# Two of the mixer's input projections as one product by Strassen's scheme in a fused decoder block

## The chip, the cores and the metric

The kernel runs on one core of a Trainium2 chip. The metric is the device time of one execution in microseconds, the median of the runs. All data is fp32 in HBM; the weights are read from there once.

## What is computed

One decoder block on 512 tokens of width 1024, in three parts, each added to the residual stream: a mixer (differential attention with 4 heads beside gated linear attention, GLA, with 4 heads), cross attention to 256 memory rows, and a mixture of 32 experts with top 4. The change touches the mixer's input projection and what the GLA half does with two of its slices:

```python
proj = h @ w_in                      # 512 x 1024 times 1024 x 3088
dq, dk_, dv_, gq, gk, gv, gr, ga = jnp.split(proj, idx, axis=-1)
o_da = diff_attention(dq, dk_, dv_, lam, positions)          # shortened
o_gla = gla_chunked(gq, gk, gv, log_a)                       # shortened
o_gla = rms_norm(o_gla, gla_norm_g) * jax.nn.silu(gr)
return jnp.concatenate([o_da, o_gla], axis=-1) @ w_out
```

gv and gr are columns 2048 to 2559 and 2560 to 3071 of the projection: each is a 512 x 1024 by 1024 x 512 product. gv is the value of the GLA, gr the input of its silu gate.

## The kernel before

All engines walk one list, `plan_steps()`; each engine takes from it, in order, what is its own, and waits on semaphores for the others. Work of an engine is therefore never taken out of turn: when the engine waits for one entry, all later entries wait behind it.

The first half of the list holds the projections q, k, g, v (128x128x512 products accumulated over k = 0..7 by `proj`, L811 to L852; in the trace one such fp32 product is two PE instructions, so a projection tile of 8 products is 16 instructions). Then come 19 attention steps, n = 0 to 18. Step n holds: scores n, combine n-1, attnT n-2 and attnV n-3, and as filler for TensorE ordinary projection tiles, cut in two ("part" and the rest) with a piece of the GLA between them. The filler is gv and gr alternately in steps 0 to 7 (one tile of 8 products a step), kx (keys of the cross attention; 256 columns) two tiles each in steps 8, 9 and 10 and one each in 11 and 12, and wo from step 13.

The path of one attention step goes through three engines. PE writes two score banks (L1060). DVE adds the mask, takes the maximum (L1693, L1694), then forms combine n-1: a scaling of `pbuf` in place (L1701) and a `scalar_tensor_tensor` of two `pbuf` halves into `abuf` (L1704). ACT takes the exponentials of scores n into `pbuf` (L1388), only after combine n-1 has read it, and then frees the two score banks. ACT also copies attnT and attnV out of PSUM (L1394, L1398), and `gla_kd` (L1403) and `gla_out` (L1407).

PSUM has 8 banks. Projection tiles take banks 0 to 3 in turn. Everything else takes banks 4 to 7 in turn (`job_at`, from L428), so a bank comes up again after four jobs, and PE waits in `begin` until its last job's reader has freed it. Counting the list off gives, for the steps that matter here: scores 3 @5,6; attnT 1 @7; attnV 0 @4; gla_out(0,0) @5; gla_state(0,0) @6; scores 4 @7,4; attnT 2 @5; attnV 1 @6; gla_out(0,1) @7; gla_state(0,1) @4; scores 5 @5,6; attnT 3 @7; attnV 2 @4; gla_scores(1,0) @5; gla_kd(1,0) @6; scores 6 @7,4; attnT 4 @5; attnV 3 @6.

A gv tile is copied out by ACT (L1350). Of a gr tile, DVE writes minus gr, clamped, to `gr_tok` (L1664) and posts `gr_neg`; ACT makes a sigmoid of it from exp, ln, exp (L1354 to L1356); DVE multiplies by the tile still in PSUM (`gr_mul`, L1668). `mix` multiplies the GLA output by `gr_tok` (L1731) and all heads by their norms (L1734).

Weights come by SyncE's DMA queue into four ring slots of 1 MB (128 x 4 x 512, four of the eight k each), two to a group of projection tiles; a slot's next load waits for the group before in it (L558). GpSimd (POOL) makes constants at the start, then waits for the last `mix` and prepares biases. In the expert part the weights of 32 experts (12 MB each) stream through eight pairs of buffers. Each of the first loads of that stream waits for a step of the cross attention or of what follows it (`load_first`, `next_pairs`), the later ones for buffers that PE has used.

Of the kernel before, what the change touches and what calls it, by code (L numbers as in the profile page):

```python
# [11 lines left out]
ACT = mybir.ActivationFunctionType  # L12
# [69 lines left out]
def plan_steps():  # L82
# [93 lines left out]
def decoder_block(nc, A, slots=SLOTS):  # L176
# [22 lines left out]
    for s in steps:  # L199
        if s[0] == "proj":  # L200
            g = (s[1], 0 if s[1] in first_col else s[2] // per_group.get(s[1], 4))
            if g not in groups:
                groups.append(g)
    DENSE = 2 * len(groups)
    UP_CHUNKS, DOWN_CHUNKS = KT, KT // 2
    PER_EXPERT = UP_CHUNKS + DOWN_CHUNKS

    with ExitStack() as ctx:
# [135 lines left out]
        def cols(n):  # L344
# [45 lines left out]
        gqk_ready, ga_ready, z_ready = sem("gqk_ready"), sem("ga_ready"), sem("z_ready")  # L390
        abs_ready, softplus_ready, expo_ready, decays_ready, gla_ready = [sem(n) for n in (
            "abs_ready", "softplus_ready", "expo_ready", "decays_ready", "gla_ready")]
        v_ready, gv_ready, gr_neg, gr_sig = sem("v_ready"), sem("gv_ready"), sem("gr_neg"), sem("gr_sig")
        kx_ready, vx_ready, qx_ready = sem("kx_ready"), sem("vx_ready"), sem("qx_ready")
        max_ready, p_ready, a_ready, aT_ready = sem("max_ready"), sem("p_ready"), sem("a_ready"), sem("aT_ready")
# [34 lines left out]
        for s in steps:  # L430
            if s[0] == "late":
                work_banks, turn["work"] = (5, 6, 7), 0
            if s[0] in ("awake", "part", "stat", "scale", "gain_loads", "memstat", "lam", "angles", "src_consts", "rope", "gla_decay", "combine", "mix", "top", "gate",
                        "gr_mul", "stat_half", "late", "select", "rows0", "onehot0"):
                continue
            for name in ([s + (k,) for k in several[s[0]]] if s[0] in several else [s]):
                kind = "proj" if s[0] == "proj" else "work"
# [81 lines left out]
        LOOP_FROM, LOOP_TURNS = 9, (NE - 11) // 3  # L519
        LOOP_TO = LOOP_FROM + 3 * LOOP_TURNS  # L520

        group_jobs = {}
        for st in steps:
            if st[0] == "proj":
# [3 lines left out]
        def _(sp_):  # L528
# [17 lines left out]
            for name, g in groups:  # L546
                for half in range(2):
                    src = A["w_in"] if name in first_col else A[square[name]]
                    c0 = first_col[name] if name in first_col else 512 * g
                    for b in x_before.get(chunk, ()):  # L550
                        sp_.dma_start(x_res[:, b, :], A["x"][0, P * b:P * b + P, :]).then_inc(x_in[b], 16)
                    if chunk == DENSE_RING:
                        small_loads()
                        load_first(0)
                    if chunk >= DENSE_RING:
                        ready(sp_, group_jobs[groups[(chunk - DENSE_RING) // 2]])
                    w = src[0].rearrange("(k p) n -> p k n", p=P)[:, 4 * half:4 * half + 4, c0:c0 + 512]
                    sp_.dma_start(ring[:, chunk % DENSE_RING, :, :], w).then_inc(dense_in[chunk % DENSE_RING], 16)  # L558
                    chunk += 1
# [68 lines left out]
        def _(g):  # L628
# [171 lines left out]
        def _(pe):  # L800
# [10 lines left out]
            def proj(s, to=KT):  # L811
# [449 lines left out]
        def _(a):  # L1261
# [23 lines left out]
            for s in steps:  # L1285
# [58 lines left out]
                elif kind == "proj" and s[1] == "g":  # L1344
                    ready(a, s)
                    act_evac(a, a.activation(gqkT[:, s[2], :], ps(s)[:, :], ACT.Copy, scale=0.125 if s[2] < 2 else 1.0), s, gqk_ready)
                elif kind == "proj" and s[1] in ("v", "gv"):
                    ready(a, s)
                    dst, done = (v_tok, v_ready) if s[1] == "v" else (gv_tok, gv_ready)
                    act_evac(a, a.activation(dst[:, s[2], :], ps(s)[:, :], ACT.Copy), s, done)  # L1350
                elif kind == "proj" and s[1] == "gr":
                    e_ = gr_tok[:, s[2], :]
                    a.wait_ge(gr_neg, s[2] + 1)
# [161 lines left out]
        def _(v):  # L1515
# [12 lines left out]
            for s in steps:  # L1528
# [102 lines left out]
                elif kind == "gla_decay":  # L1631
# [29 lines left out]
                elif kind == "proj" and s[1] == "gr":  # L1661
                    b = s[2]
                    ready(v, s)
                    v.tensor_scalar(gr_tok[:, b, :], ps(s)[:, :], -1.0, GUARD, ALU.mult, ALU.min).then_inc(gr_neg, 1)  # L1664
                elif kind == "gr_mul":
                    b, job = s[1], ("proj", "gr", s[1])
                    v.wait_ge(gr_sig, b + 1)
                    own(v.tensor_tensor(gr_tok[:, b, :], gr_tok[:, b, :], ps(job)[:, :], ALU.mult))  # L1668
                    v.sem_inc(bank_free[job_at[job][0]], 1)
# [392 lines left out]
```

## Time and profile before

| | |
|---|---|
| median of 3 runs | 1545.88 us (1542.07 to 1545.95) |
| the profiled execution | 1551.55 us, of which span 1549.8 us |
| PE busy | 1488.0 us, 96% of the span |
| DVE, ACT, POOL busy | 33%, 16%, 11% |
| granted TensorE clock over the span | 0.992 |
| bytes moved | 468 MB, most of it in the second half |

The page's 40 slices show two regimes. Up to about 500 us the PE is busy throughout, the DMA engines are mostly idle. From about 570 us the DMA engines are full (about 415 GB/s) and the PE has short waits for weights. Attention steps 0 to 18 lie between 132 and 305 us.

### The profile page before, as it was taken

How to read it: one execution, taken by the hardware profiler on the slowest of the kernel's cores; microseconds unless marked ns; L12 is line 12 of the kernel's file. 1: busy time of each engine (PE TensorE's matmuls, PEld its weight loads, DVE VectorE, ACT ScalarE, POOL GpSimd, SP SyncE). 2: the span in 40 equal slices, each digit the busy share in tenths (PEclk: the TensorE clock that was granted, in tenths of full speed). 3: DMA queues.
4: the chain of work that ended last, by engine and by line, in shares of the span. 5: the costliest groups of instructions: out<-in, count | busy, mean ns of one | idle time of the engine just before them, and what ended most of it. 6: DMA issues, size and time to landing. Idle time of an engine off the chain costs nothing.

```text
span 1549.8 us, 26956 instructions
## 1 busy us (share of the span) xinstructions
PE 1488.0 (96%) x10874; PEld 635.2 (41%) x10874; DVE 509.8 (33%) x1348; ACT 247.7 (16%) x556; POOL 174.9 (11%) x191
## 2 busy tenths in 40 slices
PE   9999999999999999988999999999999999999996
PEld 5444476545544444322334334333333333334332
DVE  3224345331124544322232222422224223232223
ACT  3023433312112111100011000110001100101002
POOL 1000000070000001111101111011110121101110
PEclk9999999999999999999999999999999999999998
DMA  6311041052153879999999999999999999999994
GB/s 249 109 54 55 1 163 55 1 181 84 54 217 136 339 297 404 414 420 412 409 420 412 412 419 404 418 415 414 420 409 421 416 420 418 413 422 419 417 388 155
DMA packets 59842, 468.31 MB, mean 302 GB/s; under 512 B 9118, under 2 KB 9218, under 8 KB 34928
## 3 DMA queue, kind: packets, MB, share of 16 engines
q1 hardware_dynamic: 48552, 443.71, 69.4%
q0 software_dynamic: 11104, 22.93, 5.6%
q8 instruction: 88, 1.44, 0.3%
q14 instruction: 26, 0.21, 0.0%
q10 hardware_dynamic: 72, 0.02, 0.0%
HBM read 454.46 MB, written 16.91 MB: 304 GB/s over the span
## 4 chain that ended last, share of the span: by engine, by line
PE 64%; DMA 31%; DVE 2%; issue 2%; ACT 1%; POOL 0%; POOLq 0%; DVEq 0%; SPq 0%; ACTq 0%
PE banks L850 25%; PE banks L910 12%; DMA arena<-in_w_up 9%; PE banks L967 8%; DMA ring<-in_w_up 7%; PE banks L934 6%; DMA x_res<-in_w_up 5%; DMA arena<-h_rows,arena 5%; DMA ring<-in_w_down 5%; PE banks L977 3%; PE banks L1148 1%; PE banks L1131 1%; PE banks L882 1%; PE banks L870 1%; PE banks L1060 1%
## 5 line engine op out<-in xcount | busy, mean ns | idle before, releaser
L910 PE MATMUL banks<-arena 128*32 128x512 f32 x1728 | 193.0, 598 | 7.3 <-DMA arena<-in_w_up 7.3
L850 PE MATMUL banks<-ring,actT 128*128 128x512 f32 x448 | 198.6, 594 | 1.0 <-DVEq L466 1.0
L1873 DVE TENSOR_SCALAR tokA<-banks 64x512 f32<-64x512 f32 x64 | 43.7, 683 | 384.3 <-PE banks L910 377.2
L910 PE MATMUL banks<-ring,arena 128*32 128x512 f32 x1344 | 149.0, 593 | 1.2 <-DMA ring<-in_w_up 1.2
L736 POOL DMA_INDIRECT arena<-h_rows,arena x31 | 33.0, 1065 | 814.6 <-DVE arena L1844 789.7
L850 PEld LDWEIGHTS banks<-ring,actT 128*128 128x128 f32 x448 | 83.0, 191 | 93.8 <-issue 91.4
L910 PEld LDWEIGHTS banks<-arena 128*32 128x32 f32 x1728 | 54.1, 110 | 129.2 <-issue 115.9
L1447 ACT ACTIVATE tokA<-tokA 128x512 f32<-128x512 f32 x32 | 20.2, 630 | 486.0 <-DVE tokA L1873 486.0
L967 PE MATMUL banks<-ring,arena 128*32 128x512 f32 x768 | 95.0, 601 | 2.9 <-DMA ring<-in_w_down 2.9
L967 PE MATMUL banks<-arena 128*32 128x512 f32 x704 | 85.9, 593 | 3.2 <-DMA arena<-in_w_down 3.2
L934 PE MATMUL banks<-ring,arena 128*32 128x512 f32 x656 | 80.3, 597 | 4.5 <-DMA ring<-in_w_up 4.5
L850 PE MATMUL banks<-actT,ring 128*128 128x512 f32 x192 | 83.5, 593 | 0.0
L910 PEld LDWEIGHTS banks<-ring,arena 128*32 128x32 f32 x1344 | 42.6, 110 | 96.9 <-issue 93.0
L910 PE MATMUL banks<-actT,arena 128*32 128x512 f32 x624 | 69.9, 594 | 2.5 <-DMA actT<-in_w_up 2.5
L850 PE MATMUL banks<-ring,tokA 128*128 128x512 f32 x128 | 56.6, 595 | 0.0
L850 PEld LDWEIGHTS banks<-actT,ring 128*128 128x128 f32 x192 | 36.3, 190 | 45.4 <-issue 45.3
L748 POOL DMA_INDIRECT acc_rows<-arena x31 | 49.8, 1605 | 44.6 <-ACT arena L1464 35.8
L1464 ACT ACTIVATE arena<-banks,arena 128x512 f32<-128x512 f32 x31 | 21.4, 689 | 205.4 <-PE banks L967 199.0
L967 PEld LDWEIGHTS banks<-ring,arena 128*32 128x32 f32 x768 | 32.6, 110 | 47.8 <-issue 25.9
L967 PEld LDWEIGHTS banks<-arena 128*32 128x32 f32 x704 | 30.6, 110 | 46.1 <-issue 20.7
L1874 DVE TENSOR_SCALAR tokA<-banks 64x512 f32<-64x512 f32 x64 | 44.4, 694 | 2.0
L1454 ACT ACTIVATE arena<-banks 128x512 f32<-128x512 f32 x32 | 19.2, 599 | 159.1 <-PE banks L882 159.1
(377 smaller groups left out, 1738.0 us busy)
## 6 DMA issues: line engine op xcount, KB each, us to landing
arena<-in_w_up SPq DMA_DIRECT2D x50, 2048.0 KB
ring<-in_w_up SPq DMA_DIRECT2D x48, 2048.0 KB, 35.2
ring<-in_w_down SPq DMA_DIRECT2D x24, 2048.0 KB, 35.6
arena<-in_w_down SPq DMA_DIRECT2D x22, 2048.0 KB
x_res<-in_w_up SPq DMA_DIRECT2D x15, 2048.0 KB
actT<-in_w_up SPq DMA_DIRECT2D x15, 2048.0 KB
x_res<-in_w_down SPq DMA_DIRECT2D x9, 2048.0 KB
actT<-in_w_down SPq DMA_DIRECT2D x8, 2048.0 KB
```

The source lines that it names most:

```text
L736: g.indirect_dma_start(out=xgA[:, :], out_offset=None, in_=h_rows, in_offset=bass.IndirectOffsetOnAxis(ap=idxA_next[:, :], axis=0), bounds ...
L748: g.indirect_dma_start(out=acc_rows, in_=yA[:, :], out_offset=bass.IndirectOffsetOnAxis(ap=idxA_cur[:, :], axis=0), in_offset=None, bounds ...
L850: mm = pe.matmul(o, lhsT, rhs, start=(k == 0), stop=(k == KT - 1))
L910: mm = pe.matmul(bank[g][32 * t:32 * t + 32, :], lhsT, w[:, 512 * t:512 * t + 512], start=False, stop=(k == KT - 1))
L934: mm = pe.matmul(bank[g][32 * t:32 * t + 32, :], lhsT, expert_chunk(q, o + k)[:, 512 * t:512 * t + 512], start=False, stop=False)
L967: mm = pe.matmul(bank[3][rr:rr + 32, :], hTA[:, k % 4, g, k // 4, :], w[:, 512 * t:512 * t + 512], start=False, stop=(k == KT - 1))
L977: mm = pe.matmul(bank[4][rr:rr + 32, :], hTB[:, k % 4, k // 4, :], w[:, 512 * t:512 * t + 512], start=(k == 1), stop=(k >= KT - 2))
L1447: a.activation(sigA, gluA, ACT.Sigmoid, scale=ALPHA).then_inc(sigA_ready, 1)
L1454: a.activation(hTA.rearrange("p i g h n -> p (i g h n)"), bank[5][:, :], ACT.Copy).then_inc(hTA_ready, 1)
L1464: a.activation(y_last if r.n == LAST else yA, bank[3][:, :], ACT.Copy, scale=gateA_tab[:, bass.ds(r.times(1), 1)]).then_inc(yA_ready, 1)
L1873: v.tensor_scalar(gluA[64 * g:64 * g + 64, :], bank[g][0:64, :], LIMIT, None, ALU.min).then_inc(gluA_ready, 1)
L1874: own_moe(v.tensor_scalar(linA[64 * g:64 * g + 64, :], bank[g][64:128, :], LIMIT, -LIMIT, ALU.min, ALU.max))
```

## The change

gv and gr become one product C = A B, A the 512 x 1024 activations, B the 1024 x 1024 weights of both. A and B are cut into quarters; Winograd's form of Strassen's scheme makes the four quarters of C from seven block products (P1 to P7 of 256 x 512 by 512 x 512) in place of eight. Each block product is 2 tiles of 4 products ("wino" q, t), one block product to each attention step 0 to 6, in the order P1, P2, P6, P5, P3, P7, P4. The 4 sums of quarters of A (each 128 x 1024 elements in SBUF) and the 4 of quarters of B (128 x 2048) are made by GpSimd; the products are added up by DVE out of PSUM. The sigmoid's argument is written to a separate buffer in `tokA`, so gr_mul has both inputs in SBUF. kx moves one step forward: two tiles in steps 7 and 8, one in each of 9 to 12.

```diff
-    extra = {n: proj("gr" if n % 2 else "gv", n // 2) for n in range(8)}
-    extra[8] = proj("kx", 0, 1)
-    extra[9] = proj("kx", 2, 3)
-    extra[10] = proj("kx", 4, 5)
+    extra = {n: [("wino", q, 0), ("wino", q, 1)] for n, q in enumerate((1, 2, 6, 5, 3, 7, 4))}
+    extra[7] = proj("kx", 0, 1)
+    extra[8] = proj("kx", 2, 3)
+    extra[9] = proj("kx", 4)
+    extra[10] = proj("kx", 5)
...
-        if n % 2 == 0 and 2 <= n <= 8:
-            steps.append(("gr_mul", n // 2 - 1))
+        if n in (7, 8):
+            steps += [("gr_mul", 2 * n - 14), ("gr_mul", 2 * n - 13)]
...
-        elif n in (8, 9, 10):
+        elif n <= 10:
             steps += extra[n][:1] + pair + extra[n][1:]
```

SyncE, the loads of the four kx chunks:

```diff
-                    if chunk >= DENSE_RING:
+                    if GV0 + DENSE_RING <= chunk < GV0 + 2 * DENSE_RING:
+                        early = chunk < GV0 + DENSE_RING + 2
+                        ready(sp_, ("wino", 2 if early else 3, 1))
+                        sp_.wait_ge(quad_sums, 2 if early else 3)
+                    elif chunk >= DENSE_RING:
```

GpSimd (`made` waits for the instruction's own end):

```diff
+            ready(g, ("qkT", 1, 3))
+            g.wait_ge(actT_lo["mix"], NB)
+            g.wait_ge(actT_hi["mix"], NB)
+            made(g.tensor_tensor(s_sums[1], rows_quad(2, 1), rows_quad(2, 2), ALU.add))
+            made(g.tensor_tensor(s_sums[2], s_sums[1], rows_quad(1, 1), ALU.subtract))
+            quad_in(g, 1, 1)
+            quad_in(g, 1, 2)
+            made(g.tensor_tensor(t_sums[1], quad(1, 2), quad(1, 1), ALU.subtract))
+            quad_in(g, 2, 2)
+            g.tensor_tensor(t_sums[2], quad(2, 2), t_sums[1], ALU.subtract).then_inc(quad_sums, 1)
+            quad_in(g, 2, 1)
+            ready(g, ("wino", 6, 1))
+            g.wait_ge(quad_sums, 1)
+            made(g.tensor_tensor(s_sums[4], rows_quad(1, 2), s_sums[2], ALU.subtract))
+            g.tensor_tensor(t_sums[4], quad(2, 1), t_sums[2], ALU.subtract).then_inc(quad_sums, 1)
+            ready(g, ("wino", 5, 1))
+            made(g.tensor_tensor(s_sums[3], rows_quad(1, 1), rows_quad(2, 1), ALU.subtract))
+            g.tensor_tensor(t_sums[3], quad(2, 2), quad(1, 2), ALU.subtract).then_inc(quad_sums, 1)
```

TensorE and ScalarE:

```diff
+                if q > 2:
+                    pe.wait_ge(quad_sums, {6: 1, 5: 1, 3: 2, 4: 2, 7: 3}[q])
+                begin(pe, s)
+                for k in range(KT // 2):
+                    mm = pe.matmul(ps(s)[:, :], a_[:, k, P * t:P * t + P], b_[:, k, :], start=(k == 0), stop=(k == KT // 2 - 1))
+                finish(mm, s)
...
+                elif kind == "wino" and s[1] == 1:
+                    ready(a, s)
+                    act_evac(a, a.activation(gv_tok[:, 2 + s[2], :], ps(s)[:, :], ACT.Copy), s, p1_ready)
+                elif kind == "wino" and s[1] in (3, 7):
+                    b = s[2] + (2 if s[1] == 7 else 0)
+                    e_ = gr_e[:, b, :]
+                    a.wait_ge(gr_neg, b + 1)
                     own(a.activation(e_, e_, ACT.Exp))
                     own(a.activation(e_, e_, ACT.Ln, bias=ones[:, 0:1]))
                     a.activation(e_, e_, ACT.Exp, scale=-1.0).then_inc(gr_sig, 1)
```

VectorE:

```diff
+                elif kind == "wino" and s[1] != 1:
+                    q, t = s[1], s[2]
                     ready(v, s)
+                    u_, w_ = gv_tok[:, 2 + t, :], gr_tok[:, 2 + t, :]
+                    if q == 2:
+                        v.wait_ge(p1_ready, t + 1)
+                        dve_evac(v, v.tensor_tensor(gv_tok[:, t, :], ps(s)[:, :], u_, ALU.add), s, gv_ready)
+                    elif q == 4:
+                        dve_evac(v, v.tensor_tensor(u_, ps(s)[:, :], u_, ALU.add), s, gv_ready)
+                    else:
+                        if q == 7:
+                            v.tensor_tensor(w_, ps(s)[:, :], w_, ALU.add)
+                        dst, src = {6: (u_, u_), 7: (u_, u_), 5: (w_, u_), 3: (gr_tok[:, t, :], w_)}[q]
+                        own(v.tensor_tensor(dst, ps(s)[:, :], src, ALU.add))
+                        v.sem_inc(bank_free[job_at[s][0]], 1)
+                    if q in (3, 7) and t == 1:
+                        for b in ((2, 3) if q == 7 else (0, 1)):
+                            v.tensor_scalar(gr_e[:, b, :], gr_tok[:, b, :], -1.0, GUARD, ALU.mult, ALU.min).then_inc(gr_neg, 1)
```

## Rows read from the trace of the kernel before

**Rows 1.** The page: span; busy time, share of the span and instructions of PE.

```profile
span 1549.8 us, 26956 instructions
...
PE 1488.0 (96%) x10874; PEld 635.2 (41%) x10874; DVE 509.8 (33%) x1348; ACT 247.7 (16%) x556; POOL 174.9 (11%) x191
```

**Rows 2.** Stretches: length, busy by engine (instructions), clock, DMA share, GB/s.

```profile
150.00:200.00 50.00, 49.77 (x161) 23.89 (x160) 18.77 (x54) 21.55 (x70) 0.00 (x0) 1.00 0.11 40
...
700.00:900.00 200.00, 188.25 (x1786) 67.20 (x1782) 57.93 (x154) 19.09 (x31) 24.30 (x19) 1.00 1.01 412
```

**Rows 3.** Timeline of PE, steps 0, 3, 4: start, duration, instructions.

```profile
132.56 7.13 PE L850 MATMUL banks<-ring,actT 128*128 128x512 f32 x16
...
157.10 0.49 PE L1060 MATMUL banks<-arena 64*128 64x128 f32 x4
...
161.35 0.61 PE L1102 MATMUL banks<-arena,gsc 128*128 128x128 f32 x4
...
170.21 0.61 PE L1102 MATMUL banks<-arena,gsc 128*128 128x128 f32 x4
```

**Rows 4.** Timeline of SP, the load of gr's weights.

```profile
132.24 0.92 SPq L558 DMA_DIRECT2D ring<-in_w_in  x2
```

**Rows 5.** A stretch of 1 us, columns as in rows 2: that load ends.

```profile
139.00:140.00 1.00, 1.00 (x6) 0.30 (x4) 0.00 (x0) 0.27 (x1) 0.00 (x0) 1.00 0.47 174
```

**Rows 6.** Timeline of POOL, its two-input operations.

```profile
320.79 6.00 POOL L693 TENSOR_TENSOR arena<-arena 96x3072 f32<-96x3072 f32 x1
...
332.83 6.33 POOL L696 TENSOR_TENSOR arena<-arena 32x3072 f32<-32x3072 f32 x1
```

**Rows 7.** Timeline of DVE beside the first of them.

```profile
321.84 0.69 DVE L1686 TENSOR_TENSOR x_res<-x_res,banks 128x512 f32<-128x512 f32 x1 [4.10 <-PE banks L850]
322.78 4.57 DVE L1555 TENSOR_SCALAR tokA<-x_res,small 128x1024 f32<-128x1024 f32 x1 [0.25 <-DVE x_res L1686]
```

**Rows 8.** Line 1555 over the kernel: ns min/median/max.

```profile
L1555 DVE TENSOR_SCALAR tokA<-x_res,small x8: 752/754/4569, 6.4 to 331.5; 128x1024 f32<-128x1024 f32 x8
```

**Rows 9.** Timeline of DVE: step 3's combine, a gr tile's argument, step 10's mix.

```profile
158.89 0.35 DVE L1701 TENSOR_SCALAR pbuf<-pbuf,small 128x128 f32<-128x128 f32 x1
159.27 0.35 DVE L1704 SCALAR_TENSOR_TENSOR abuf<-pbuf,small 128x128 f32<-128x128 f32 x1
...
165.86 0.69 DVE L1664 TENSOR_SCALAR arena<-banks 128x512 f32<-128x512 f32 x1 [2.82 <-PE banks L850]
...
231.46 1.23 DVE L1734 TENSOR_TENSOR tokA<-tokA,small 128x1024 f32<-128x1024 f32 x1
```

**Rows 10.** Timeline of ACT: step 2's sigmoid, step 3's exponential and gla_out.

```profile
149.16 0.63 ACT L1354 ACTIVATE arena<-arena 128x512 f32<-128x512 f32 x1 [3.88 <-DVE arena L1664]
...
150.58 0.63 ACT L1356 ACTIVATE arena<-arena 128x512 f32<-128x512 f32 x1
...
159.72 0.37 ACT L1388 ACTIVATE pbuf<-banks,small 128x128 f32<-128x128 f32 x1 [1.92 <-DVE abuf L1704]
...
162.33 0.39 ACT L1407 ACTIVATE tokA<-banks 128x256 f32<-128x256 f32 x1
```

**Rows 11.** Timeline of PE: beginnings of steps 9 and 10, one kx tile.

```profile
214.60 0.92 PE L1060 MATMUL banks<-arena 64*128 64x384 f32 x4
...
216.17 3.62 PE L850 MATMUL banks<-arena,ring 128*128 128x256 f32 x16
...
224.39 0.92 PE L1060 MATMUL banks<-arena 64*128 64x384 f32 x4
```

**Rows 12.** Timeline of PE: two waits in the expert part.

```profile
836.24 0.63 PE L870 MATMUL banks<-ident,arena 128*128 128x128 f32 x4 [2.90 <-DMA arena<-h_rows,arena]
...
932.24 0.63 PE L870 MATMUL banks<-ident,arena 128*128 128x128 f32 x4 [1.93 <-DMA arena<-h_rows,arena]
```

**Rows 13.** Stretches behind these waits, columns as in rows 2.

```profile
838.00:839.00 1.00, 1.00 (x16) 0.55 (x10) 0.97 (x3) 0.00 (x0) 0.00 (x0) 1.00 1.08 401
...
934.00:937.00 3.00, 3.00 (x20) 1.35 (x16) 2.94 (x9) 0.00 (x0) 0.00 (x0) 0.50 1.04 381
```

More of the change, by code:

```diff
@@ L203, in decoder_block @@
                 groups.append(g)
+        elif s == ("wino", 1, 0):
+            groups += [("gv", 0), ("gr", 0)]
     DENSE = 2 * len(groups)
@@ L304, in decoder_block @@
         half_rows, pick31, y_last = pbuf[:, 0, :], aT[:, 1, :], aT[:, 0, :]
+        t_sums = {}
+        t_sums[1] = t_sums[3] = kxT.rearrange("p k n -> p (k n)").rearrange("p (k n) -> p k n", k=KT // 2)
+        t_sums[2] = t_sums[4] = vx.rearrange("p b n -> p (b n)").rearrange("p (k n) -> p k n", k=KT // 2)
+        s_sums = {}
+        s_sums[2] = s_sums[4] = tokA[:, 2, :].rearrange("p (k n) -> p k n", k=KT // 2)
+        s_sums[1] = s_sums[3] = tokA[:, 3, :].rearrange("p (k n) -> p k n", k=KT // 2)
+        gr_e = tokA[:, 2:4, :].rearrange("p b n -> p (b n)").rearrange("p (b n) -> p b n", b=NB)
         hT = arena[:, at_kx - 2 * D:at_kx].rearrange("p (b k n) -> p b k n", b=2, k=KT)
@@ L392, in decoder_block @@
             "abs_ready", "softplus_ready", "expo_ready", "decays_ready", "gla_ready")]
+        quad_sums, p1_ready = sem("quad_sums"), sem("p1_ready")
         v_ready, gv_ready, gr_neg, gr_sig = sem("v_ready"), sem("gv_ready"), sem("gr_neg"), sem("gr_sig")
@@ L436, in decoder_block @@
             for name in ([s + (k,) for k in several[s[0]]] if s[0] in several else [s]):
-                kind = "proj" if s[0] == "proj" else "work"
+                kind = "proj" if s[0] in ("proj", "wino") else "work"
                 b = turn[kind] % 4 if kind == "proj" else work_banks[turn[kind] % len(work_banks)]
@@ L520, in decoder_block, with quad, quad_in, rows_quad @@
         LOOP_TO = LOOP_FROM + 3 * LOOP_TURNS
+        GV0 = 2 * groups.index(("gv", 0))
+        assert GV0 % DENSE_RING == 0
+        quad_slot = {(1, 1): 0, (2, 1): 1, (1, 2): 2, (2, 2): 3}
+        def quad(i, j):
+            return ring[:, quad_slot[(i, j)], :, :]
+        def quad_in(eng, i, j):
+            eng.wait_ge(dense_in[quad_slot[(i, j)]], 16 * (GV0 // DENSE_RING + 1))
+        def rows_quad(i, j):
+            return actT[:, 4 * (j - 1):4 * j, 2 * P * (i - 1):2 * P * i]
         group_jobs = {}
@@ L852, in proj, with wino @@
                     finish(mm, s)
+            def wino(s):
+                q, t = s[1], s[2]
+                if s == ("wino", 1, 0):
+                    chunk[0] += 4
+                a_ = {1: rows_quad(1, 1), 2: rows_quad(1, 2), 4: rows_quad(2, 2), 6: s_sums[2], 5: s_sums[1], 3: s_sums[4], 7: s_sums[3]}[q]
+                b_ = {1: quad(1, 1), 2: quad(2, 1), 3: quad(2, 2), 6: t_sums[2], 5: t_sums[1], 7: t_sums[3], 4: t_sums[4]}[q]
+                if q < 4:
+                    quad_in(pe, *{1: (1, 1), 2: (2, 1), 3: (2, 2)}[q])
+                if q > 2:
[4 more added lines that the diff above has]
+                finish(mm, s)
             def index(r):
@@ L993, in _ @@
                         awake(s[1], job_at[("proj", s[2], s[3])][0])
+                elif kind == "wino":
+                    wino(s)
                 elif kind == "proj":
@@ L1346, in _ @@
                     act_evac(a, a.activation(gqkT[:, s[2], :], ps(s)[:, :], ACT.Copy, scale=0.125 if s[2] < 2 else 1.0), s, gqk_ready)
-                elif kind == "proj" and s[1] in ("v", "gv"):
+                elif kind == "proj" and s[1] == "v":
                     ready(a, s)
[L1349 to L1353, printed above, removed]
+                    act_evac(a, a.activation(v_tok[:, s[2], :], ps(s)[:, :], ACT.Copy), s, v_ready)
+                elif kind == "wino" and s[1] == 1:
[5 more added lines that the diff above has]
+                    a.wait_ge(gr_neg, b + 1)
                     own(a.activation(e_, e_, ACT.Exp))
@@ L1660, in _ @@
                     v.sem_inc(gla_ready, 1)
-                elif kind == "proj" and s[1] == "gr":
-                    b = s[2]
+                elif kind == "wino" and s[1] != 1:
+                    q, t = s[1], s[2]
                     ready(v, s)
-                    v.tensor_scalar(gr_tok[:, b, :], ps(s)[:, :], -1.0, GUARD, ALU.mult, ALU.min).then_inc(gr_neg, 1)
+                    u_, w_ = gv_tok[:, 2 + t, :], gr_tok[:, 2 + t, :]
[13 more added lines that the diff above has]
+                            v.tensor_scalar(gr_e[:, b, :], gr_tok[:, b, :], -1.0, GUARD, ALU.mult, ALU.min).then_inc(gr_neg, 1)
                 elif kind == "gr_mul":
-                    b, job = s[1], ("proj", "gr", s[1])
+                    b = s[1]
                     v.wait_ge(gr_sig, b + 1)
-                    own(v.tensor_tensor(gr_tok[:, b, :], gr_tok[:, b, :], ps(job)[:, :], ALU.mult))
-                    v.sem_inc(bank_free[job_at[job][0]], 1)
+                    own(v.tensor_tensor(gr_tok[:, b, :], gr_tok[:, b, :], gr_e[:, b, :], ALU.mult))
                 elif kind == "memstat":
```

## The prediction

> **What bounds the kernel now.** I read the page first. PE is busy for 1488.0 of 1549.8 us [rows 1], but that covers two regimes, which the stretches show. At 150 to 200 us PE is busy 49.77 of 50 us and the DMA share is 0.11; at 700 to 900 us the DMA share is 1.01 at 412 GB/s and PE waits 12 of 200 us [rows 2]. The change lies in the first regime. The expert stream lies in the second, but each of its first loads is released by a step of PE's list after the attention, so it starts earlier or later by what the attention gains or loses. I count 1 to 1. The chain of waits from 100 to 330 us is PE almost alone: what PE saves is saved, and every wait put in PE's way is paid in full.
>
> Then the timeline, for how near the other engines are. In step 3 ACT's exponential starts at 159.72 [rows 10]; it frees bank 5 some 0.6 us later (its 0.37 and a read of the accumulator), and PE needs bank 5 for gla_out(0,0) at 161.35 [rows 3]. That is 1 us of slack in a step of 8.7 us. The exponential itself waited for combine 2, whose last instruction starts at 159.27 [rows 9].
>
> **What is removed.** A tile of 8 products takes 7.13 us [rows 3]. gv and gr were 8 tiles, now 14 half tiles: 64 products become 56, so one tile's time goes, 7.1 us. The cadence of steps 0 to 6 stays (7.1 us of filler each), step 7 gets the kx pair that step 8 had.
>
> **The sums on GpSimd.** 3072 elements took 6.00 and 6.33 us [rows 6], 2 ns each: 2048 elements 4.0 to 4.2 us, 1024 elements 2.0. First use: gr's weights are asked for at 132.24 [rows 4] and are in before 140 [rows 5]; they arrive in order, the first half about 138. T1 138.2 to 142.2, T2 to 146.6. PE wants P6 after steps 0 and 1, whose content has the same length as before, at 149.1. No wait, 2.5 us to spare. T4 and T3 end at 163.3 and, below, 175.8, each before its product. S1 and S2 run at 105 to 109 beside tile v, for nothing. The Trainium skill ("GPSIMD Engine Reference", Elementwise — side-by-side cycle accounting) gives 4497 ns for 2048 elements, above my row; by it T2 ends at 147.7, still in time, and each stall below grows by 0.5 us.
>
> **What these sums do to DVE.** At 322.78 a `tensor_scalar` from SBUF to SBUF took 4.57 us [rows 7], where this line's median is 0.754 [rows 8]. It ended at 327.35; GpSimd's 6.00 us operation ended at 326.79 [rows 6]. The `tensor_tensor` at 321.84 with one input in PSUM took its usual 0.69 beside the same operation [rows 7]. So a DVE scaling in SBUF waits until GpSimd's running operation ends; one with an input in PSUM does not. Of the new DVE work all tile sums read PSUM: free of this. L1701 of every combine is exactly the kind that waits, and exponential, banks and PE are queued behind it. Three bursts:
>
> - T1, T2 (to 146.6) over combine 0, wanted at 141.4. Its exponential comes at 147 instead of 142.3; PE next needs those banks at 148.3. Cost 0.
> - S4, T4. They start when P6 is done, 157.2: S4 to 159.2, T4 159.3 to 163.3. DVE's new sum of P6 (0.69 and its own wait, about 0.9, [rows 9] for the size) puts scores 3 back to 158.1, so L1701 is wanted at 159.5, just inside T4. It ends 163.65, combine 164.05, exponential frees bank 5 at 164.7 and bank 6 at 165.4. PE wanted gla_out at 161.35 and gla_state 0.5 later: 3.8 us lost.
> - S3, T3, when P5 is done (now 169.7): T3 171.8 to 175.8. L1701 wanted at 172.2. Exponential 176.6, bank 7 free at 177.25, wanted at 174.2; bank 4 0.3 after its turn: 3.4 us lost.
>
> If L1701 slipped in ahead of T4 or T3, its `scalar_tensor_tensor` would come next, and no row of this trace shows whether two SBUF inputs wait. The skill ("SBUF — State Buffer", Who interferes with whom) says that they do, against an instruction of GpSimd that reads SBUF. By it the loss stays whatever the order; without it either stall can shrink to nothing. No run here shows it. Bounds of both stalls: 0 and 8.5.
>
> **ACT's new wait.** At its entry for P3, first half, ACT waits for `gr_neg`, which DVE posts only after P3's second half, at the end of step 4 (E). Behind it in ACT's queue is gla_out(0,1), whose bank 7 is the next for attnT 3. DVE: sum 0.69, own wait 0.25, argument 0.43 from SBUF: E+1.5; ACT: the three functions from 149.16 to 151.21 [rows 10], 2.05: E+3.65; gla_out 1.2 (its first part 0.39, [rows 10]): E+4.9. PE wants bank 7 at E+0.65: 4.3 us lost. The same at P7: sums of two tiles, argument, sigmoid, then gla_kd(1,0) in bank 6, which attnV 3 takes: 4.8 less 0.95, 3.9 us lost. Before, `gr_neg` was posted at the gr tile itself and each sigmoid ran with nothing behind. Lower bound 0 for none (if I mistook the order), no upper beyond 9.
>
> **Thinner steps 9 and 10.** A step lasted 9.8 us there [rows 11], and one kx tile of 3.62 goes from each: 6.3. DVE's part of a step is about 4 us and ACT's ends at 6.9, so step 9 fits. Step 10 has mix 0, whose last instruction started 7.1 us after the step did and takes 1.23 [rows 9, 11]. With the step 3.6 shorter, it runs into step 11, kx's copy and gla_scores' copy follow, and attnT 9 waits for the latter's bank: 0.3 and 2.4 us lost, bounds 0 and 4. gr_mul in steps 7 and 8 (4 of 0.69) finds 10 us steps: 0.
>
> **TensorE's clock.** The four long stalls last 3.4 to 4.3 us. After a wait of 1.93 us the granted clock was 0.50 soon after, its lower level of 1.2 GHz; after one of 2.90 it stayed 1.00, 2.4 GHz [rows 12, 13]. It was low for the 3 us of its row and a little beside it: 1.6 us of work lost each time. I take two of four: 3.2, bounds 0 and 7.
>
> **The sum.** -7.1 + 3.8 + 3.4 + 4.3 + 3.9 + 2.7 + 3.2 = +14.2. The profiled execution would go from 1551.55 to 1565.7; that one lay 5.7 over the median, so the median goes from 1545.88 to 1560.
>
> **Rivals.**
> 1. The gain arrives whole: the waits find slack that I don't see. 1545.9 - 7.1 = 1538.8. For it: DVE is busy 19 and ACT 22 of 50 us [rows 2]. Against: order, not load, makes these waits. With partial losses up to 1541. Chance 0.08.
> 2. GpSimd doesn't hold combine where it matters (L1701 comes between two sums and the second instruction doesn't wait), the rest as above, with at most one clock fall: -7.1 + 8.2 + 2.7 + 0 to 1.6 = +4 to +5: 1550. This is the slower side's mild form and straddles the bound. Chance 0.2, half of it within 0.3%.
> 3. ACT's wait costs nothing, GpSimd's does: -7.1 + 7.2 + 2.7 + 1.6 = +4.4: 1550. Against: the queue order is plain in the list. Chance 0.07.
> 4. Clock low after each stall and sums at 4.5 us: 1560 + 3.8 + 2 = 1566. Chance 0.12.
> 5. My forecast, 1554 to 1564: 0.53.
>
> The range, 1548 to 1566, leaves out rival 1 and the mild end of 2 and 3. Differences below 0.3%, 4.6 us, are about what a measurement of this kernel can't tell from none. Faster by more than that 0.08, within 0.13 (half of rivals 2 and 3), slower 0.79.
>
> **What the profile after would show.** PE: one tile's L850 time less; waits before L1102 of 3 to 4 us in steps 3 and 4, before attnT (L1067's place) in 5 and attnV in 6, a shorter one in step 11. DVE: L1701 up to 4 us long in steps 1, 3 and 4, tile sums at 0.69. ACT: exp, ln, exp of a tile only after DVE's argument, gla_out behind. POOL: eight operations of 2 and 4 us. I am wrong if POOL's sums take well under 4 us or L1701 stays at 0.35, if PE's waits in steps 5 and 6 are under 1 us, or if a wait before P6 shows that the weights or T2 came late.

## The result, and the profile after

The changed kernel takes 1566.93 us (1564.33 to 1568.68, 4 runs) against 1544.16 us for the kernel before beside it (1542.07 to 1545.95, 4 runs): ratio 1.0140, 95% interval 1.0118 to 1.0161. It is 1.4% slower. The two medians lie 22.8 us apart; the ratio, which isn't formed from these two medians, gives 21.6 us. Forecast was +14.2. The page of its profiled execution (1566.68 us), to be read beside [rows 1], with the 40 slices of PE and of its clock:

```profile
span 1564.9 us, 26964 instructions
...
PE 1495.3 (96%) x10858; PEld 648.7 (41%) x10858; DVE 530.9 (34%) x1362; ACT 246.1 (16%) x554; POOL 202.6 (13%) x199
...
PE   9999799999999999989999999999999999999997
...
PEclk9999899999999899999999999999999999999999
```

PE has 16 instructions fewer and is busy for 7 us more: a hole in the fifth slice, and a lower clock in the same slice and in the fourteenth. The timeline of PE in the changed kernel (start, duration, instructions, idle time before them) shows the hole:

```profile
158.09 3.60 PE L913 MATMUL banks<-arena,tokA 128*128 128x512 f32 x8
165.31 0.68 PE L1166 MATMUL banks<-arena,gsc 128*128 128x128 f32 x4 [3.62 <-ACTq L476]
...
167.00 4.75 PE L913 MATMUL banks<-arena,tokA 128*128 128x512 f32 x8
...
179.87 1.20 PE L1166 MATMUL banks<-arena,gsc 128*128 128x128 f32 x4 [3.56 <-ACTq L476]
...
181.71 4.23 PE L913 MATMUL banks<-ring,tokA 128*128 128x512 f32 x8
...
190.59 0.45 PE L1131 MATMUL banks<-ident,abuf 128*128 128x128 f32 x1 [4.01 <-ACTq L1478]
...
191.27 6.26 PE L913 MATMUL banks<-arena,tokA 128*128 128x512 f32 x8
...
206.53 0.46 PE L1139 MATMUL banks<-arena,aT 128*128 128x128 f32 x2 [3.33 <-ACTq L476]
206.82 5.29 PE L913 MATMUL banks<-arena,actT 128*128 128x512 f32 x8
...
269.96 1.58 PE L1124 MATMUL banks<-arena 64*128 64x512 f32 x4
```

There are four waits for a bank, before gla_out(0,0), gla_out(0,1), attnT 3 and attnV 3. Behind each of them eight instructions that take 3.60 us at full clock take 4.23 to 6.26. The last row is the beginning of step 13; in the kernel before it is this one:

```profile
251.00 1.58 PE L1060 MATMUL banks<-arena 64*128 64x512 f32 x4
```

Step 0 begins at 132.12, so steps 0 to 12 take 137.84 us; in the kernel before they take 118.86 (132.14 to 251.00). They are 18.98 us longer here. PE's idle time in them is 16.2 us against 0.6. I use this length below. It is steadier than the run's time: a second profile of the kernel before gives 118.87. With long waits it is less steady: the changed kernel and e9_banks below, which have the same steps, differ by 0.94.

The next rows are of GpSimd and DVE in the changed kernel: first GpSimd's sums, then DVE's work around the combine of steps 1, 3 and 4 (L1781 and L1784 here are L1701 and L1704 of the kernel before), with two tile sums (L1741):

```profile
137.92 4.51 POOL L719 TENSOR_TENSOR arena<-ring 128x2048 f32<-128x2048 f32 x1 [27.83 <-DMA ring<-in_w_in]
142.50 4.50 POOL L721 TENSOR_TENSOR arena<-ring,arena 128x2048 f32<-128x2048 f32 x1
157.49 2.36 POOL L725 TENSOR_TENSOR tokA<-actT,tokA 128x1024 f32<-128x1024 f32 x1 [10.48 <-PE banks L913]
159.92 4.50 POOL L726 TENSOR_TENSOR arena<-ring,arena 128x2048 f32<-128x2048 f32 x1
171.84 2.35 POOL L728 TENSOR_TENSOR tokA<-actT 128x1024 f32<-128x1024 f32 x1 [7.42 <-PE banks L913]
174.27 4.59 POOL L729 TENSOR_TENSOR arena<-ring 128x2048 f32<-128x2048 f32 x1
```

```profile
141.40 1.11 DVE L1781 TENSOR_SCALAR pbuf<-pbuf,small 128x128 f32<-128x128 f32 x1
142.54 4.61 DVE L1784 SCALAR_TENSOR_TENSOR abuf<-pbuf,small 128x128 f32<-128x128 f32 x1
...
157.39 0.69 DVE L1741 TENSOR_TENSOR arena<-banks,arena 128x512 f32<-128x512 f32 x1 [2.70 <-PE banks L913]
...
159.49 0.43 DVE L1781 TENSOR_SCALAR pbuf<-pbuf,small 128x128 f32<-128x128 f32 x1
159.96 4.61 DVE L1784 SCALAR_TENSOR_TENSOR abuf<-pbuf,small 128x128 f32<-128x128 f32 x1
...
171.79 0.69 DVE L1741 TENSOR_TENSOR arena<-banks,arena 128x512 f32<-128x512 f32 x1 [3.94 <-PE banks L913]
...
174.17 0.35 DVE L1781 TENSOR_SCALAR pbuf<-pbuf,small 128x128 f32<-128x128 f32 x1
174.55 4.47 DVE L1784 SCALAR_TENSOR_TENSOR abuf<-pbuf,small 128x128 f32<-128x128 f32 x1
```

An instruction of 0.35 us [rows 9] takes 4.61, 4.61 and 4.47 us, and ends each time within 0.2 us of GpSimd's sum. The tile sums of L1741, with an input in PSUM, run beside GpSimd's sums of 157.49 and 171.84 and keep their 0.69. ACT, in step 5, has its sigmoid in front of gla_out(0,1), whose bank attnT 3 waits for until 190.59:

```profile
187.28 0.63 ACT L1421 ACTIVATE tokA<-tokA 128x512 f32<-128x512 f32 x1 [5.17 <-DVE tokA L1745]
...
189.23 0.37 ACT L1474 ACTIVATE tokA<-banks 128x256 f32<-128x256 f32 x1
```

### The profile page after: what moved, and what is told of

Same layout as the page of the kernel before. It is cut to its first block, busy times and chain, and to the rows that moved or that the text cites. A ratio compares the mean times of both kernels' runs of the same rounds, so it can differ in the third digit from the quotient of the medians.

```text
span 1564.9 us, 26964 instructions
## 1 busy us (share of the span) xinstructions
PE 1495.3 (96%) x10858; PEld 648.7 (41%) x10858; DVE 530.9 (34%) x1362; ACT 246.1 (16%) x554; POOL 202.6 (13%) x199
## 4 chain that ended last, share of the span: by engine, by line
PE 68%; DMA 26%; DVE 3%; issue 2%; ACT 1%; POOL 0%; POOLq 0%; DVEq 0%; ACTq 0%; SPq 0%
PE banks L897 21%; PE banks L972 14%; DMA arena<-in_w_up 9%; PE banks L1029 9%; DMA ring<-in_w_up 7%; PE banks L996 6%; DMA arena<-h_rows,arena 5%; PE banks L1039 3%; PE banks L913 3%; DMA x_res<-in_w_up 2%; DMA ring<-in_w_down 2%; PE banks L1212 1%; PE banks L932 1%; PE banks L1195 1%; PE banks L944 1%
## 5 line engine op out<-in xcount | busy, mean ns | idle before, releaser
L897 PE MATMUL banks<-ring,actT 128*128 128x512 f32 x320 | 141.0, 595 | 1.0 <-DVEq L477 1.0
L1514 ACT ACTIVATE tokA<-tokA 128x512 f32<-128x512 f32 x32 | 20.2, 630 | 485.4 <-DVE tokA L1953 485.4
L897 PEld LDWEIGHTS banks<-ring,actT 128*128 128x128 f32 x320 | 59.4, 190 | 69.9 <-issue 67.9
```

Of the source, the lines that this page charges most:

```text
L897: mm = pe.matmul(o, lhsT, rhs, start=(k == 0), stop=(k == KT - 1))
L1514: a.activation(sigA, gluA, ACT.Sigmoid, scale=ALPHA).then_inc(sigA_ready, 1)
```

## The experiments

All edits are against the changed kernel unless said otherwise. "Steps" is the length of steps 0 to 12 from PE's timeline; "gather" is the time from GpSimd's last store of h_rows (the token rows that the experts read) to its first indirect gather of them, which the last experiments need. Each ratio is against executions of the kernel before taken beside the run, with medians of 1544.16 (changed), 1546.81 (e1 to e4), 1544.12 (e0, e5 to e7) and 1545.66 us (e8 to e10). So the ratios can be compared with each other, and the medians of different groups can't.

| run | steps, us | gather, us | median, us | ratio to before (95%) |
|---|---|---|---|---|
| before | 118.86 | 24.52 | 1544.16 | 1 |
| changed | 137.84 | 28.64 | 1566.93 | 1.0140 (1.0118 to 1.0161) |
| e0_before | 118.87 | 24.53 | 1546.08 | 1.0002 (0.9988 to 1.0015) |
| e1_sigmoid_later | 127.66 | 28.55 | 1555.89 | 1.0062 (1.0041 to 1.0083) |
| e2_small_sums | 128.07 | 28.57 | 1558.50 | 1.0086 (1.0057 to 1.0114) |
| e3_fill | 130.32 | 28.64 | 1556.56 | 1.0077 (1.0048 to 1.0107) |
| e4_before_sums | 128.13 | 24.51 | 1556.39 | 1.0074 (1.0047 to 1.0101) |
| e5_both | 116.74 | 28.56 | 1546.80 | 1.0019 (1.0004 to 1.0033) |
| e6_both_kx | 114.69 | 30.14 | 1543.67 | 0.9987 (0.9972 to 1.0002) |
| e7_kx | 136.08 | 25.78 | 1564.60 | 1.0113 (1.0085 to 1.0142) |
| e8_all_and_banks | 114.34 | 24.53 | 1541.34 | 0.9969 (0.9956 to 0.9981) |
| e9_banks | 138.78 | 24.51 | 1562.10 | 1.0110 (1.0084 to 1.0135) |
| e10_before_banks | 118.86 | 30.04 | 1549.02 | 1.0016 (1.0000 to 1.0032) |

**ACT's order.** The sigmoids get entries of their own at the end of steps 5 to 8, gr_mul follows one step later:

```diff
-        if n in (7, 8):
-            steps += [("gr_mul", 2 * n - 14), ("gr_mul", 2 * n - 13)]
+        if 6 <= n <= 9:
+            steps.append(("gr_mul", n - 6))
...
+        if 5 <= n <= 8:
+            steps.append(("gr_sigmoid", n - 5))
...
-                elif kind == "wino" and s[1] in (3, 7):
-                    b = s[2] + (2 if s[1] == 7 else 0)
+                elif kind == "gr_sigmoid":
+                    b = s[1]
```

> The changed kernel with one thing moved: ACT's entries for the four sigmoids come at the end of steps 5, 6, 7 and 8 (one each) and gr_mul one step behind each, so that ACT no longer waits for gr_neg with gla_out(0,1) and gla_kd(1,0) behind it. My theory (ACT's order of work costs its own share): PE's waits of 4.01 us before attnT 3 and 3.33 us before attnV 3 go, and with them two of the four falls of the clock; step 13 begins 10 to 12 us earlier than the 269.96 of the changed kernel, time 1555 to 1558 us. Rival (GpSimd's hold on DVE is the cause of all four waits and ACT's wait only shows it): these two waits stay or come back elsewhere, less than 2 us gained.

The steps are 10.2 us shorter. PE's timeline of this run has the first two waits as they were, and 0.31 and 0.81 us in steps 5 and 6 in place of 4.01 and 3.33:

```profile
165.31 1.19 PE L1168 MATMUL banks<-arena,gsc 128*128 128x128 f32 x4 [3.62 <-ACTq L478]
...
180.60 0.94 PE L1168 MATMUL banks<-arena,gsc 128*128 128x128 f32 x4 [3.57 <-ACTq L478]
...
191.80 1.00 PE L1150 MATMUL banks<-arena 64*128 64x128 f32 x4 [0.31 <-ACTq L478]
...
201.96 1.00 PE L1150 MATMUL banks<-arena 64*128 64x128 f32 x4 [0.81 <-ACTq L478]
```

So ACT's wait is a cost of its own. Of the 10.2 us, 6.2 are idle time of PE (7.3 less 1.1); the other 3.9 are PE's rows getting shorter, and from 190 us on the clock is 1.00 in this run. The rival falls.

**GpSimd's hold, by cutting the sums.** The second and third pair in pieces of 256 elements:

```diff
-            made(g.tensor_tensor(s_sums[4], rows_quad(1, 2), s_sums[2], ALU.subtract))
-            g.tensor_tensor(t_sums[4], quad(2, 1), t_sums[2], ALU.subtract).then_inc(quad_sums, 1)
+            for k in range(4):
+                made(g.tensor_tensor(s_sums[4][:, k, :], rows_quad(1, 2)[:, k, :], s_sums[2][:, k, :], ALU.subtract))
+            for k in range(8):
+                c = slice(256 * (k % 2), 256 * (k % 2) + 256)
+                made(g.tensor_tensor(t_sums[4][:, k // 2, c], quad(2, 1)[:, k // 2, c], t_sums[2][:, k // 2, c], ALU.subtract))
+            g.sem_inc(quad_sums, 1)
```

> The changed kernel with GpSimd's second and third pair of sums (S4, T4 and S3, T3) cut into pieces of 256 elements, 12 instructions in place of 2, each waiting for the one before. GpSimd does the same work and a little more. Theory (a DVE instruction waits until GpSimd's running one ends): the longest L1781 or L1784 in steps 3 and 4 falls from 4.6 to about 1 us, PE's waits of 3.62 and 3.56 us before gla_out go to under 0.5, and two falls of the clock with them; step 13 begins 8 to 11 us earlier, time 1556 to 1559. Rival (the two engines share the traffic, so that the whole burst slows DVE however it is cut): the waits stay within 1 us of what they were, no gain.

GpSimd now needs 6.34 us for eight pieces, where one sum took 4.50, and the steps are 9.8 us shorter. GpSimd's, then DVE's timeline of this run:

```profile
160.79 6.34 POOL L729 TENSOR_TENSOR arena<-ring,arena 128x256 f32<-128x256 f32 x8
```

```profile
160.03 0.83 DVE L1792 SCALAR_TENSOR_TENSOR abuf<-pbuf,small 128x128 f32<-128x128 f32 x1
...
168.82 0.90 DVE L1789 TENSOR_SCALAR pbuf<-pbuf,small 128x128 f32<-128x128 f32 x1
169.76 0.84 DVE L1792 SCALAR_TENSOR_TENSOR abuf<-pbuf,small 128x128 f32<-128x128 f32 x1
```

The same sums in more time cost DVE half a microsecond an instruction: it waits for the piece that runs, and the two engines don't share the traffic of the whole burst. PE's wait of 3.62 is gone and that of 3.56 is 0.48; the two behind ACT's sigmoids stay at 4.01 and 3.34.

**GpSimd's hold alone, on the kernel before.**

```diff
+            src = kxT.rearrange("p k n -> p (k n)")
+            dst = vx.rearrange("p b n -> p (b n)")
+            for job in (("proj", "gv", 1), ("proj", "gr", 1)):
+                ready(g, job)
+                made(g.tensor_tensor(dst[:, 0:D], src[:, 0:D], src[:, D:2 * D], ALU.add))
+                made(g.tensor_tensor(dst, src, src, ALU.add))
+                g.sem_inc(extra_sums, 1)
```

> The kernel before, all its work unchanged, plus on GpSimd alone two pairs of additions of the changed kernel's sizes (1024 and 2048 elements, into a buffer that is free), begun when the tiles of step 2 and of step 3 are done; DVE and ACT wait for them only at their first kx and vx copies. Theory (GpSimd's hold is enough by itself): L1704 up to 4.6 us long in steps 3 and 4, PE waits about 3 us before gla_out in both, two falls of the clock; 8 to 11 us slower than before, 1552 to 1555. Rival (it needs the changed kernel's extra DVE sums to become late): within 2 us of before.

The steps are 9.3 us longer though nobody uses these sums. In this run's timelines of DVE and of PE:

```profile
160.23 3.71 DVE L1715 SCALAR_TENSOR_TENSOR abuf<-pbuf,small 128x128 f32<-128x128 f32 x1
```

```profile
164.68 1.13 PE L1111 MATMUL banks<-arena,gsc 128*128 128x128 f32 x4 [2.67 <-ACTq L466]
...
178.03 0.85 PE L1111 MATMUL banks<-arena,gsc 128*128 128x128 f32 x4 [2.57 <-ACTq L466]
```

There are waits of 5.2 us in two places (5.5 with one of 0.26 behind), which is all of PE's added idle time. The other 3.8 us are in PE's rows, at a granted clock of 0.97 over the steps. The median, 1556.39, lies above the expected 1552 to 1555, but the kernel before beside it had 1546.81: 9.6 us slower by the medians and 11.4 by the ratio, where 8 to 11 were expected. The rival falls.

**The clock.** Products that nobody reads, in front of the four waits, in the bank that the next projection tile takes:

```diff
+                stalled = {("gla_out", 0, 0): (("wino", 5, 1), 12), ("gla_out", 0, 1): (("wino", 3, 1), 12),
+                           ("attnT", 3): (("wino", 7, 0), 14), ("attnV", 3): (("wino", 4, 0), 11)}
+                if s in stalled:
+                    begin(pe, stalled[s][0])
+                    awake(stalled[s][1], job_at[stalled[s][0]][0])
```

> The changed kernel with products of the identity by itself (24, 24, 28 and 22 instructions, results overwritten) put into PE's list in front of the four places where it waits. They fill the waits and remove none. Theory (each wait also brings the clock down, 7 us in all by the stretched products behind the waits, where I had 3.2 in the sum): granted clock 1.00 from 160 to 215 us, step 13 begins 5 to 7 us earlier, time 1560 to 1562. Rival (the low clock costs nothing of its own, since the next wait ends by another engine's time): step 13 within 1.5 us of before, time 1565 to 1568.

The stretch 160 to 218 us in the changed kernel, and then in this run (length, busy by engine, clock, DMA share, GB/s):

```profile
160.00:218.00 58.00, 43.33 (x114) 20.13 (x114) 26.45 (x45) 18.37 (x56) 11.37 (x3) 0.85 0.21 73
```

```profile
160.00:218.00 58.00, 54.24 (x247) 34.13 (x246) 30.79 (x56) 21.67 (x69) 11.23 (x3) 1.00 0.21 73
```

The granted clock is 1.00 in this stretch, the steps are 7.5 us shorter, and gla_out(0,0) starts at 165.16 where it started at 165.31: the first wait ends when it did. Of each wait 0.7 to 1.0 us is left behind the added products. So the low clock cost 7.5 us of its own, and it followed four waits of four. Both expected figures were too small: 5 to 7 us in the steps, and 1560 to 1562 us, where 1556.56 was measured. By the ratio the run gains 9.7 us, 2 more than the steps show; with intervals of 0.2 to 0.3% I make nothing of that.

**kx's tiles, and both repairs together.**

```diff
-    extra[7] = proj("kx", 0, 1)
-    extra[8] = proj("kx", 2, 3)
-    extra[9] = proj("kx", 4)
-    extra[10] = proj("kx", 5)
+    extra[7] = proj("kx", 0)
+    extra[8] = proj("kx", 1)
+    extra[9] = proj("kx", 2, 3)
+    extra[10] = proj("kx", 4, 5)
```

> The edits of e1_sigmoid_later and e2_small_sums together: all 56 products, all sums, no long wait left. Theory (the waits are separate costs and the saved 7.1 us are real on PE): of 19.0 us that step 13 began later than before, 7.5 + 8.0 us of waits in steps 3 to 6 go and with them the 7.5 us of low clock; left are -7.1 for the products, 2.1 for the thin steps 10 and 11 and about 1 to 2 of short waits: step 13 begins 3 to 4 us earlier than before's 251.0, time 3 to 4 us under before, ratio 0.998. Rival (the saving was never there, since GpSimd's sums hold PE or DVE in other ways): step 13 at 251 or later, ratio 1.000 or above.

> As e5_both, and kx's tiles spread otherwise: one in steps 7 and 8, two in 9 and 10, so that steps 9 and 10 are as long as in the kernel before and steps 7 and 8, which also hold a gla_out, lose one. Theory (mix 0 needs a long step 10): the waits in steps 10 and 11 go and none appears in 7 and 8; step 13 begins 5 to 7 us earlier than before's 251.0, ratio 0.996. Rival (any step with one tile is too thin): the same 2 us are lost in step 8 or 9 instead, step 13 as in e5_both.

> The changed kernel with kx's tiles spread as in e6_both_kx and nothing else. Theory: the wait of 0.94 us before attnT 9 and the stretched score products of steps 10 and 11 go; step 13 begins about 2 us earlier than 269.96, time 1564 to 1565. Rival (GpSimd's and ACT's delays leave DVE behind, so that steps 7 and 8 need their length): unchanged or later.

Steps: 116.74, 114.69 and 136.08. The two repairs together save 21.1, a little more than the sum of each (10.2 and 9.8); the steps end 2.1 us shorter than before. Spreading kx saves 2.05 in one pair and 1.76 in the other; counted from the beginning of step 7, where the edit sets in, it is 2.3 in both. But the expected figures were missed. The steps gained 2.1 and 4.2 us on the kernel before, where 3 to 4 and 5 to 7 were expected. In time e5_both is 0.19% slower than before where 0.2% faster was expected, and e6_both_kx, expected at 0.996, can't be told from the kernel before. The attention had gained 4.2 us and the whole next to nothing.

> The kernel before, unchanged, as a second profile of it. Its first profiled execution took 1551.55 us, 5.7 over the median. Theory (that one was slow in the expert part only): step 13 begins at 251.0 within 0.3 us again, while the span is 3 to 7 us shorter, ratio 1.000. Rival (the attention part varies from run to run): step 13 elsewhere by over 1 us.

This showed that the attention part of this kernel doesn't vary (118.87 against 118.86), so the loss lay behind it. Its profiled execution took 1546.47 us, 5 less than the first of the same kernel.

**Behind step 18.** The rows of GpSimd, side by side, show where. From its last store of h_rows to the first gather the kernel before takes 24.52 us, the changed one and e5 28.6, e6 30.1 and e7 25.8. PE's timeline there (L1173 is `select` 0, the first product that picks rows for the experts, L1018 the transposes of nT 3), before:

```profile
505.54 2.02 PE L1173 MATMUL banks<-arena,actT 128*128 128x96 f32 x16 [0.95 <-DVEq L465]
508.14 0.66 PE L1018 MATMUL banks<-ident,actT 128*128 128x128 f32 x4 [0.58 <-DVE actT L1549]
```

and changed:

```profile
523.40 2.00 PE L1237 MATMUL banks<-arena,actT 128*128 128x96 f32 x16
527.10 0.66 PE L1082 MATMUL banks<-ident,actT 128*128 128x128 f32 x4 [1.69 <-DVE actT L1616]
528.08 1.12 PE L1082 MATMUL banks<-ident,actT 128*128 128x128 f32 x4 [0.32 <-DVE actT L1616]
```

The wait before select 0 is gone, and what was 0.95 and 0.58 is now one wait of 1.69, behind which four products take 1.12 us in place of 0.66. Stretches of the changed kernel:

```profile
529.00:532.00 3.00, 3.00 (x28) 2.47 (x26) 0.78 (x4) 0.60 (x1) 0.37 (x1) 0.50 0.96 389
532.00:535.00 3.00, 3.00 (x18) 2.95 (x15) 0.39 (x2) 0.28 (x1) 0.00 (x0) 0.50 0.35 141
535.00:538.00 3.00, 3.00 (x19) 2.99 (x19) 1.27 (x7) 0.21 (x1) 0.00 (x0) 0.51 0.89 262
```

The granted clock is 0.50 there, the lower level of 1.2 GHz. My explanation is the count of tiles. Projection tiles take banks 0 to 3 in turn; eight gv and gr tiles bring the turn back to 0, fourteen half tiles leave it at 2. Every later tile then has another bank, the last one (co 7) bank 1 and not 3, so select 0, which takes bank 3, no longer waits for its copy. One edit, which moves the turn on by two, tests this on three kernels: it puts the turn right in two of them and wrong in the kernel before.

```diff
+                if name == ("proj", "kx", 0):
+                    turn[kind] += 2
```

> The kernel before with nothing but the turn of banks shifted by two from the first kx tile on, as the changed kernel has it. Theory: PE starts select 0 without its 0.95 us wait and then waits 1.70 us in one piece before nT 3; the clock falls, first gather 28 to 30 us behind the last h_rows; 3 to 5 us slower than before, ratio 1.002 to 1.003. Rival: no difference.

> The changed kernel with only the turn of banks put right in this way. Theory: step 13 begins at 269.96 within 0.3 us, first gather 24.5 us behind the last h_rows in place of 28.6, time 1562 to 1563. Rival (the fall behind step 18 comes with the lateness of everything and not with the banks): 28.6 stays, 1566.

> e6_both_kx with one line more: the turn of projection tiles over banks 0 to 3 skips two at the first kx tile, so that from there on every tile has the bank that it has in the kernel before (14 half tiles leave the turn at 2 where 8 tiles left it at 0). Theory: select 0 then waits for bank 3 as before, the wait before nT 3 is cut in two (0.95 and 0.58 us in place of 1.70), the clock doesn't fall there, and the first gather follows the last h_rows by 24.5 us in place of 30.1; 4 to 6 us faster than e6_both_kx, 1538 to 1540, ratio to before 0.996. Rival (the fall comes from elsewhere, or the expert part takes the time back): 24.5 isn't reached, or the time stays at 1543.

GpSimd's last store and first gather in e10_before_banks, then PE's wait there:

```profile
509.78 0.53 POOL L730 DMA_DIRECT2D h_rows<-actT  x1 [15.51 <-DVE actT L1551]
...
539.82 1.10 POOL L738 DMA_INDIRECT arena<-h_rows,arena  x1 [28.99 <-DVE arena L1846]
```

```profile
508.56 0.66 PE L1020 MATMUL banks<-ident,actT 128*128 128x128 f32 x4 [1.69 <-DVE actT L1551]
```

The shift alone makes the kernel before wait 1.69 us in one piece and gather 5.5 us later. Taking it away gives 24.51 in the changed kernel and 24.53 in e8. So the late gather comes from the turn of banks.

What it costs in time is less clear. e10 comes out 0.16% slower (2.5 us), and its interval touches 1. e9 stands at 1.0110 where the changed kernel stood at 1.0140, e8 at 0.9969 where e6 stood at 0.9987 (2.8 us, where 4 to 6 were expected); in both pairs the intervals overlap. One reason why a time can move less than the gather is in the rows behind it. In the kernel before, PE waits for the gathered rows and the clock falls again; in the changed kernel that wait is absent. The rows are of the kernel before (PE, the stretch behind the wait, GpSimd's second gather), then of the changed kernel:

```profile
544.02 0.63 PE L870 MATMUL banks<-ident,arena 128*128 128x128 f32 x4 [1.98 <-DMA arena<-h_rows,arena]
...
546.00:550.00 4.00, 4.00 (x20) 3.59 (x24) 3.55 (x6) 1.12 (x2) 0.00 (x0) 0.50 0.89 373
...
559.28 1.01 POOL L736 DMA_INDIRECT arena<-h_rows,arena  x1 [22.96 <-DVE arena L1844]
```

```profile
565.05 0.66 PE L932 MATMUL banks<-ident,arena 128*128 128x128 f32 x4
...
577.59 1.01 POOL L783 DMA_INDIRECT arena<-h_rows,arena  x1 [18.21 <-DVE arena L1924]
```

e0 and e8 have this wait too (1.95 and 1.98 us); e9 and e10 don't. The second gather of e10 comes 2.1 us later than that of e0_before, counted from step 0, where its first came 5.5 us later.

e9's steps came out 0.9 longer than the changed kernel's, a miss: its four waits are the same to 0.01 us, but the clock stayed low for other lengths. e8 takes 1541.34 against 1545.66 us: 0.3% faster than the kernel before, with all 56 products and all sums, interval 0.9956 to 0.9981. Its steps are 4.5 us shorter than before, 2.6 short of the 7.1: PE is idle for 1.4 us more than before, and busy for 1.2 us more than 7.1 less, at a granted clock of 1.00.

## Why the prediction was right, and where it was not

The direction was right. 1566.93 us lies above the forecast's own 1554 to 1564 and 0.9 us above the upper end of the range, 1548 to 1566. The two points at fault are the clock term and a cost that wasn't in the sum. What came is rival 4, which I had given 0.12: the clock fell after each long wait, and the sums of 2048 elements took 4.5 us. Its figure of 1566 is near the measured one partly by luck. It adds 2 us for the longer sums, which didn't lengthen the two stalls, and lacks the turn of banks.

- *Products, -7.1.* Right as far as the runs go: PE has 16 instructions fewer, and e8, without the long waits, keeps 4.5 us of it in the steps.
- *T1 and T2 cost PE nothing.* Right to 0.2 us: P6 starts at 149.10, where the tile in its place started at 148.92. The start of T1 was put at 138.2 (137.92 measured), its length at 4.0 to 4.2, where it is 4.51. The Trainium skill ("GPSIMD Engine Reference", Elementwise — side-by-side cycle accounting) gives 4497 ns, and the trace agrees: 4.50 to 4.59 us. (The 147.7 that I worked out by it for the end of T2 is a slip: 138.2 and two such sums make 147.2. Measured was 147.00.)
- *Stalls of steps 3 and 4, 3.8 and 3.4.* Measured 3.62 and 3.56, but not by the step as written. I had L1701 caught inside T4 and T3. GpSimd's small sum began at 157.49 and took 2.36 us, not 2.0, so T4 began at 159.92. L1701's instruction went ahead of it (0.43 us), and the next one, with two SBUF inputs, was held. In step 4 everything came 2 us later than I had it (P5 was done at 171.7 and not 169.7), since the first low clock lay between, and there too the second instruction was the one held. From the rows alone this case had a lower bound of 0. The Trainium skill ("SBUF — State Buffer", Who interferes with whom) states that two SBUF inputs contend with a GpSimd instruction that reads SBUF; the trace agrees, 4.61, 4.61 and 4.47 us for 0.35. By that rule the price doesn't hang on the order, and it didn't. Rival 2, which needed the opposite, falls.
- *ACT's wait, 4.3 and 3.9.* Measured 4.01 and 3.33, with e1 as the proof that it is a cost of its own. Rival 3 falls.
- *Thin steps, 2.7.* Measured 2.1 and 1.8 by e5 against e6 and by e7, 2.3 in both if counted from step 7.
- *Clock, 3.2.* The mis-sized term: 7.5 measured, above even my upper bound of 7. I took two falls of four, from two waits in the expert part that had gone either way, at 1.6 us each. Here all four waits had one behind them, in e7 and e9 too, and they cost 1.9 us each; e3 priced them by removing them.
- *Not in the sum: the turn of banks.* I had counted off the banks 4 to 7 around the attention and not the banks 0 to 3 at the end of the list. "I count 1 to 1" for what lies behind the attention failed there. Step 13 is 18.98 us late and the first gather another 4.12, 23.1 together. That this is so near the 22.8 of the medians proves little: at the second gather 18.3 us are left against the first profile of the kernel before and 19.7 against e0_before, whose span is 20.2 us shorter than the changed kernel's.

The waits (14.5), the clock (7.5), the thin steps (2.3) and -7.1 add up to 17.2 of the 18.98. The last 1.8 us aren't waits: PE's added idle time of 15.6 us is the four waits (14.5), one of 0.94 before attnT 9 and 0.1 more. They lie in longer PE rows, and I haven't taken them apart. That the profiled execution of before lay 5.7 over its median was of its part behind the attention. The forecast of 1565.7 for the profiled one after came near the 1566.68 by luck: it took the 5.7 over, and that execution wasn't over its own median.

## What to carry to other kernels

Moving vector work to GpSimd is priced by the longest single GpSimd instruction that reads SBUF. Set it against the slack of the DVE instructions with two SBUF inputs (or scalings within SBUF) that can meet it. Cut such work into pieces shorter than that slack, even where the pieces cost more in sum. Where PE is otherwise never idle, a wait can bring the clock down as well: the four waits of 3.3 to 4.0 us here cost about half as much again (7.5 on 14.5 us). An edit that changes how many jobs go through a rotation of banks changes every later job's bank, so count the rotation through to the end of the list. When an engine takes its work in a fixed order, put a wait behind the entries that others need, not in front.

## What had not been expected of the hardware

One wait of 1.69 us in place of 0.95 and 0.58 us 2 us apart (much the same idle time) took the clock to 1.2 GHz from about 528 to 538 us in the changed kernel and beyond 522 us in e10_before_banks, while none of the five kernels and profiles with the split wait shows a fall there. How long the clock stays low varies: all eight traces with the wait in one piece show the fall, but in e7_kx it is over by about 529 us and the gather comes only 1.3 us later than before, while in e6_both_kx it comes 5.6 us later. The runs don't show why.

GpSimd's `tensor_tensor` of 2048 elements took 4.50 us as a subtraction of two different inputs and 3.60 in e4_before_sums as an addition of a tensor to itself. At 1024 elements with two different inputs both operations took 2.35 us. Which property of the operands makes the difference was not tried.
